# A fused two-block kernel: the perceptron steps of the second half take fewer gather ticks

**Profiler page.** One profiled execution on the slowest core, in us unless ns is written; L12 is line 12 of the kernel. 1 busy time (PEld: TensorE's weight loads), 2 busy tenths in 40 slices (PEclk: granted clock), 3 DMA queues, 4 the chain that ended last, 5 costly groups with the idle time before them and its releaser, 6 DMA issues.

```text
span 4228.6 us, 48329 instructions
## 1 busy us (share of the span) xinstructions
PE 3567.9 (84%) x18133; PEld 2303.8 (54%) x18133; DVE 2035.3 (48%) x4724; ACT 1010.6 (24%) x2324; POOL 1275.1 (30%) x1494
## 2 busy tenths in 40 slices
PE   7888988999999967899988999999778987555555
PEld 4455544555555556788877876776455653211111
DVE  3566044452232278211442154556666566667764
ACT  3565023200000121200432222113522312112111
POOL 0000001064223000000000034444434567776775
PEclk9899999999999988999988999999879999888787
DMA  5335911443433213643312379999757999999998
GB/s 187 120 120 191 292 45 32 159 154 127 146 134 127 102 73 124 217 164 139 105 40 80 122 267 344 363 357 346 258 191 253 365 376 400 410 409 409 393 409 355
DMA packets 341825, 941.29 MB, mean 223 GB/s; under 512 B 25864, under 2 KB 105172, under 8 KB 329076
## 3 DMA queue, kind: packets, MB, share of 16 engines
q0 software_dynamic: 150832, 565.17, 35.2%
q1 hardware_dynamic: 190368, 372.77, 24.3%
q10 hardware_dynamic: 420, 0.62, 0.0%
HBM read 910.16 MB, written 103.81 MB: 240 GB/s over the span
## 4 chain that ended last, share of the span: by engine, by line
PE 65%; DVE 14%; DMA 6%; ACT 6%; issue 5%; POOL 4%; SPq 0%; DVEq 0%; ACTq 0%
PE bank L780 21%; PE bank L2779 8%; PE bank L3015 6%; PE bank L2755 5%; DMA arena<-in_peer_v,arena 3%; PE bank L2556 3%; DMA ring<-in_peer_u,arena 2%; DVE ring L2412 2%; POOL arena L1257 2%; POOL ring L1248 2%; PE bank L2608 2%; PE bank L2713 1%; PE bank L2738 1%; PE bank L2874 1%; PE bank L2471 1%
## 5 line engine op out<-in xcount | busy, mean ns | idle before, releaser
L1248 POOL DMA_INDIRECT ring<-in_peer_u,arena x512 | 518.5, 1013 | 1319.7 <-DVE arena L2349 789.8
L3015 PE MATMUL bank<-arena 64*64 64x512 f32 x4096 | 605.5, 716 | 319.7 <-issue 304.5
L1257 POOL DMA_INDIRECT arena<-in_peer_v,arena x512 | 506.6, 989 | 187.2 <-issue 144.9
L3015 PEld LDWEIGHTS bank<-arena 64*64 64x64 f32 x4096 | 164.2, 153 | 676.3 <-issue 674.8
L780 PE MATMUL bank<-hT,ring 128*128 128x256 f32 (+1 forms) x1536 | 446.2, 453 | 3.3 <-ACT hT L683 3.3
L780 PE MATMUL bank<-arena,ring 128*128 128x256 f32 (+1 forms) x1536 | 442.1, 450 | 0.0
L2412 DVE SCALAR_TENSOR_TENSOR ring<-ring,bank 128x1024 f32<-128x1024 f32 x256 | 308.9, 1220 | 220.2 <-DMA ring<-in_peer_u,arena 218.8
L780 PEld LDWEIGHTS bank<-hT,ring 128*128 128x128 f32 x1536 | 294.1, 192 | 154.1 <-issue 127.1
L2779 PE MATMUL bank<-hT,ring 128*128 128x256 f32 x1536 | 361.9, 395 | 14.0 <-DVE hT L2120 13.2
L780 PEld LDWEIGHTS bank<-arena,ring 128*128 128x128 f32 x1536 | 291.9, 190 | 148.9 <-issue 121.7
L2779 PEld LDWEIGHTS bank<-hT,ring 128*128 128x128 f32 x1536 | 300.6, 198 | 93.8 <-issue 49.0
(11 more groups left out here) (541 smaller groups left out, 5066.9 us busy)
## 6 DMA issues: line engine op xcount, KB each, us to landing
ring<-in_mlp_w SPq DMA_DIRECT2D x32, 2048.0 KB, 7.8
ring<-in_ada_w SPq DMA_DIRECT2D x24, 2048.0 KB, 10.5
ring<-late_weights SPq DMA_DIRECT2D x40, 1024.0 KB, 7.9
late_weights<-in_mlp_w SPq DMA_DIRECT2D x32, 1024.0 KB, 11.7
ring<-weights_kept SPq DMA_DIRECT2D x32, 1024.0 KB, 7.8
s_store<-arena POOLq DMA_DIRECT2D x8, 2816.0 KB, 9.7
ring<-in_w_in SPq DMA_DIRECT2D x10, 2048.0 KB, 7.8
arena<-s_store SPq DMA_DIRECT2D x16, 1024.0 KB, 6.3
```

Of the source, the lines that this page charges most:

```text
L1248: pool.indirect_dma_start(u_row[k % ERING], None, I["peer_u_2"][0], bass.IndirectOffsetOnAxis(idxs[:, k // EXPERTS, k % EXPERTS:k % EXPERT ...
L1257: pool.indirect_dma_start(v_row[v % ERING], None, I["peer_v_2"][0], bass.IndirectOffsetOnAxis(idxs[:, v // EXPERTS, v % EXPERTS:v % EXPERT ...
L3015: last = pe.matmul(banks[2 * r + n][QUADS[r if y == 0 else 1 - r], :], diag[QUADS[r], s, :], v_row[s][QUADS[r], 512 * n:512 * n + 512], st ...
```

**Old kernel.**

| what | value |
|---|---|
| time, median of 3 runs | 4236.82 us (4235.8 to 4237.7) |
| the profiled execution's own time | 4230.35 us |
| its span in the profile | 4228.6 us |
| PE busy | 3567.9 us (84%) |
| DVE busy | 2035.3 us (48%) |
| ACT busy | 1010.6 us (24%) |
| POOL busy | 1275.1 us (30%) |
| HBM traffic over the span | 240 GB/s |

**Computes.**

```python
z = gelu(y) @ w_glu;  x = x + mod[2] * (za * sigmoid(zb))          # first block, last layer
x = x + mod[5] * square(relu(h @ w1)) @ w2                         # its perceptron
x = x + hybrid_mixer(rmsnorm(x), ...)                              # second block
x = x + memory_cross_attention(rmsnorm(x), rmsnorm(mem), ...)
def block(tb, ib, gb):                                             # peer_ffn, 128 tokens at a time
    act = gelu(einsum('phkd,pd->phk', u_tab[ib], tb)) * gb
    return einsum('phk,phkd->pd', act, v_tab[ib])
return rmsnorm(x + peer_ffn(...))
```

**Patch.** Only the table of placement costs changes: the entries of the gated unit, the norm behind it and the perceptron (`glu`, `lsq`, `lsum`, `lscl`, `up`, `dn`) go down by about a quarter. No instruction is added or removed. The perceptron's part ends at tick 77 in place of 92, and the mixer, the attention and their norms get ticks 77 to 214 in place of 92 to 214.

```diff
-SIDE_COST = {"glu": 68, "lsq": 4, "lsum": 34, "lscl": 4, "up": 34, "dn": 34, "msq": 4, ...
+SIDE_COST = {"glu": 50, "lsq": 3, "lsum": 25, "lscl": 3, "up": 25, "dn": 25, "msq": 4, ...
```

More of the change, by code:

```diff
@@ L182 @@
 SCORE_LEAD, KEY_LEAD, PAIR_LEAD, NUMBER_LEAD, SHARE_LEAD = 28, 24, 20, 15, 10
-SIDE_COST = {"glu": 68, "lsq": 4, "lsum": 34, "lscl": 4, "up": 34, "dn": 34, "msq": 4, "msum": 34, "mscl": 4, "lruz": 4, "ab": 20, "sp1": 10, "sp2": 10, "sp3": 15, "xr": 34, "gate": 34, "lg": 14,
+SIDE_COST = {"glu": 50, "lsq": 3, "lsum": 25, "lscl": 3, "up": 25, "dn": 25, "msq": 4, "msum": 34, "mscl": 4, "lruz": 4, "ab": 20, "sp1": 10, "sp2": 10, "sp3": 15, "xr": 34, "gate": 34, "lg": 14,
              "le": 10, "ls": 15, "qkv": 34, "z": 34, "gq": 4, "gs": 6, "gr": 8, "gn": 12, "ktok": 12, "vtok": 12, "pa": 40, "pb": 40, "eye": 10,
```

**Estimate beforehand.** TensorE was taken to bound the perceptron stretch, the mixer's own chains much of the mixer, transfers the tail. The perceptron's 14 us less 5 us and 5 us left a gain of about 4 us: 4232 us, range 4212 to 4250 us.

**Effect.** Change in run time: +0.18%.

| | before | changed |
|---|---|---|
| time, median of 34 runs | 4235.43 us (4232.69 to 4237.70) | 4242.86 us (4237.12 to 4250.25) |
| the profiled execution's own time | 4230.35 us | 4238.81 us |
| its span | 4228.6 us | 4237.0 us |

The changed kernel is slower by 7.4 us: the ratio is 1.0018, with a 95% interval of 1.0013 to 1.0024.

What follows compares the result with a forecast made beforehand.

Steps and rivals of the forecast that it cites:

- The perceptron's gain: Perceptron stretch, TensorE nearly always busy: the row sums of the 15 ticks leaving it, 15 x 0.94 = 14 us.
- The price of 15 more ticks in the mixer: Behind the perceptron: 5 us for 5 ticks where TensorE is nearly full, 5 us for 10 where it idles.
- that term: 3250 to 3430 us, TensorE nearly full: 5 of the 15 ticks cost their 0.94 us again, 5 us.
- The other term: Mixer with TensorE idle time: 10 ticks whose VectorE products partly delay the chain, half a microsecond each, 5 us.
- The wait of 52.3 us: Triangular inverses' copies waiting on PE: if the 10 ticks' sums fit into such waits, they are free, gain 9 us.
- The other side: Mixer's chain: 10 ticks' products and sums in line, 22 against 9 us, about 4250 us; slower by over 0.2%: 0.24.

Runs made afterwards that it cites:

- the main run: The changed kernel with VectorE's choice of experts for unit 4 alone 14 ticks earlier, among the norm and gate steps again: 4220.10 us.

**Why the prediction was wrong.**

It forecast a gain of about 4 us (4232 us); the kernel became 7.4 us slower. The range of 4212 to 4250 us holds the time, the direction is wrong. The main cause is VectorE's choice of experts (for each token the 16 best keys, then the 16 best pairs, then the experts' numbers), which is bound to fixed ticks: one such choice, called unit 4, came to stand among the `qkv` products where TensorE waits for it. With that choice alone moved back to the gate steps, the changed kernel took 4220.1 us, 20 to 23 us less.

**The perceptron's gain was nearly right.** The forecast was 14 us, the row sums of the 15 ticks that leave that stretch. The perceptron ends 17.8 us earlier (2861.1 for 2878.9), and with the perceptron's steps alone moved it ended 19.3 us earlier.

**The price of 15 more ticks in the mixer was near by its size, in part by luck.** The forecast was 10 us: 5 for ticks in the last part, where TensorE is nearly full, and 5 for the others. With unit 4's choice put back and all 15 ticks in the mixer, the stretch from the perceptron's end to the first queries took 553.1 us for 544.0 before, 9.1 us more; with the choice of the next unit put back as well it took 557.7, 13.7 more. The part where TensorE is nearly full (scan, attention and the way to the first queries) grew by 7.5 us, 241.5 for 234.0, so that term had the right cause and was somewhat small. The other term is not borne out: half a microsecond for each tick was put down to VectorE's products of `u` rows, but with those products cut to a sixteenth in both kernels the changed one stayed slower, by 19.9 us. Nor did the sums vanish into idle time: TensorE's row sums in the stretch grew by 16.3 us (148.39 for 132.07), and its idle time grew, too, from 89.8 to 108.3. The wait of 52.3 us that the prediction named as room for free sums is ScalarE's wait for TensorE's products; it shows no idle time of TensorE.

**The step that failed: in the mixer the prediction charged the 15 ticks with row sums and products alone, and put the choice of experts at nothing, as if it kept its place among the mixer's steps.** The mixer's steps moved by up to 15 ticks, the choice did not, and so it met other steps. With only unit 4's choice put back to the gate steps, the changed kernel took 4220.1 for 4242.9 us, 22.8 us less (20 when each is compared with the runs of the kernel before beside it), and was 0.3% faster than before. So without that collision the change would have gained 13 to 15 us.

The trace of the changed kernel shows how 6.3 us of VectorE's work stand inside a wait of TensorE of 7.66 us. Lines of its timeline view (start, duration, engine, line, operation, in brackets the idle time before and what ended it), VectorE first:

```profile
2972.95 0.87 DVE L2293 MAX8 arena<-arena 128x8 f32<-128x128 f32 x4
...
2978.52 0.76 DVE L2315 TENSOR_TENSOR arena<-arena 128x256 f32<-128x256 f32 x2
2979.31 0.48 DVE L2081 TENSOR_SCALAR ring<-bank,vec_cols 128x256 f32<-128x256 f32 x1
...
2981.64 0.48 DVE L2088 SCALAR_TENSOR_TENSOR ring<-bank,vec_cols,ring 128x253 f32<-128x253 f32 x1
```

Then ScalarE:

```profile
2982.15 0.42 ACT L1550 ACTIVATE ring<-ring 128x256 f32<-128x256 f32 x1 [10.96 <-DVE ring L2088]
2982.47 0.33 ACT L1703 ACTIVATE arena<-arena,rstd 128x64 f32<-128x64 f32 x1
```

Then TensorE:

```profile
2970.81 4.48 PE L2779 MATMUL bank<-hT,ring 128*128 128x256 f32 x20
2982.95 3.69 PE L3015 MATMUL bank<-arena 64*64 64x512 f32 x16 [7.66 <-ACT arena L1703]
2986.57 4.71 PE L2779 MATMUL bank<-hT,ring 128*128 128x256 f32 x16
2991.21 1.95 PE L3015 MATMUL bank<-arena 64*64 64x512 f32 x16
...
3002.77 3.36 PE L3015 MATMUL bank<-arena 64*64 64x512 f32 x16 [5.96 <-ACT arena L1703]
```

The key choice holds VectorE from 2972.95 to 2979.28 us. The convolution of the next `qkv` tile (L2081 to L2088) stands behind it in program order; ScalarE waits 10.96 us for that tile, and the diagonal of the next row sums (L1703), which needs nothing of the convolution, stands behind the tile in ScalarE's order. TensorE's row sums wait for the diagonal, 7.66 us, and the `qkv` products behind them wait as well. Then the 16 matmuls run in 3.69 us, for 1.95 a little later. The pair choice does it again 20 us on, with 5.96 us. These waits are not the choice's alone: the convolution itself takes 2.8 us, and TensorE waits for the diagonals in these steps without a choice, too. In the `qkv` stage such waits came to 14.4 us before, 20.8 in the changed kernel and 10.6 with unit 4 put back. So about 10 us of the 20 are these waits; 1.8 us more are matmul time in the same stage (59.10 for 57.29), 4.8 us are in the stage behind it (58.0 for 53.2), and 2.4 us in the norm and gate steps. The page "PSUM — Partial Sum Buffer" of the Trainium skill, section "Engine vs sequencer instructions", says that VectorE's and ScalarE's queues are strictly first in, first out; the lines above agree, with the diagonal held up behind the tile for 11 us.

In the kernel before, the same choice ran while TensorE was busy for 59.07 of 60.40 us in the norm and gate steps: there it cost next to nothing. The next unit's choice moved as well, from the stage ahead of the triangular inverses into them, and with it the final rows of the first output tokens. The inverses became 24.6 us longer and the stage ahead 24.3 us shorter; TensorE idles in both. This was no loss: with that choice put back, too, the kernel took 4228.1 us, 8 us more than with unit 4 alone put back.

**The other side was named, with another cause.** The prediction's way to a slower kernel was each tick's product and sums in line in the mixer's chain, 22 us, 4250 us. The direction came true, the mechanism not.

A part of the loss is the same collision in small. The norm and gate steps took 68.6 for 60.4 us, and 66.2 with unit 4 back. In the changed kernel unit 3's experts' numbers, at their fixed tick, hold VectorE for 3.1 us ahead of the norm's scaling (L2120), and TensorE waits 4.04 us for it. Before, they ran during the perceptron, and the wait was 0.81 us. The changed kernel first, then the kernel before, timeline view:

```profile
2875.69 5.10 PE L2779 MATMUL bank<-hT,ring 128*128 128x256 f32 x14 [4.04 <-DVE hT L2120]
```

```profile
2890.01 6.74 PE L2779 MATMUL bank<-hT,ring 128*128 128x256 f32 x30 [0.81 <-DVE hT L2120]
```

With the choice of units 2 to 7 ten ticks earlier, so that these numbers are back in the perceptron, the wait was 0.85 us. What stays open: the other 5 us of these steps, why the choice in the inverses is better by 8 us, and the 7.4 us by which the mixer's steps from `qkv` on grew when only the perceptron had moved. The reverse of the main run, unit 4's choice alone moved among the `qkv` products of the kernel before, was not run.

**What to carry to other kernels.**

When a schedule is stretched or closed up, look for work that is bound to other counters and stays where it is: list what it meets before and after. Here about 13 us of VectorE's work cost next to nothing beside a full TensorE, and 20 us or more where TensorE's next products waited for VectorE by way of ScalarE. Stages that shift such a block among themselves can show large opposite differences in a trace, as the inverses and the stage ahead did; only their sum counts, and putting back one block at a time tells which of them the time pays for.

**What the runs showed of the hardware.**

Taking matmuls away did not shorten the mixer's stretch. With three quarters of the row sums' matmuls out, it took 543.8 for 544.0 us, and TensorE's mean granted clock fell from 0.89 to 0.81. If TensorE is at one of two levels all the time, 0.5 and 1.0 of full speed (1.2 and 2.4 GHz), an estimate from these means is 2 x (1 - 0.89) x 544.0 = 120 us at 1.2 GHz before, and 207 us then. The matmuls that stayed as they were took 355.72 for 322.14 us. The page "TensorE: Matmul & The Clock Gate" of the Trainium skill, section "What's actually happening", says that the throttled state is the default and that activity releases it; this pair agrees with it. A run without some of TensorE's work is therefore, in a stretch where TensorE waits often, no measure of that work's price.
